# Attention block: the keys' half of the q-k-v projection first, the queries' half second

## The chip, the cores and the metric

The kernel runs on one core of a Trainium2 chip, in one launch. The metric is the device time in microseconds (us). The time before the change is the median of three runs. All numbers below are of the kernel before.

## The reference, cut to what matters

The model is a chain of two blocks on 256 tokens of width 1024: a first block (an attention with an index, a pooling mixer and a gathered feed-forward), then two layers of feed-forward, mixer, feed-forward. The mixer of the second layer is the one that is changed, a causal attention of 8 heads of 128. With 256 tokens there is a single block of keys, so that what is left of it is this:

```python
qkv = (h @ w_qkv).reshape(bsz, seq, 3, N_HEADS, HEAD_DIM_2)
q = rms_norm_2(qkv[:, :, 0], q_gain).astype(f32)
k = rms_norm_2(qkv[:, :, 1], k_gain).astype(f32)
v = qkv[:, :, 2].astype(f32)
q = partial_rope(q, cos, sin) * (HEAD_DIM_2 ** -0.5)
k = partial_rope(k, cos, sin)
s = where(causal, einsum('bqhd,bkhd->bqhk', q, k), -inf)
out = einsum('bqhk,bkhd->bqhd', softmax(s), v)
return out @ w_out
```

`rms_norm_2` divides each head of each token by the root of the mean of its squares (plus 1e-6) and multiplies by a gain per column; `partial_rope` turns the first 32 columns of a head.

## The kernel before, in words

Five engines each run their own list of instructions, and semaphores order them. Weights stream through a ring of four slots (`ring`, `NS = 4`): SyncE (SP) starts each load once the unit that used the slot before has been consumed (`unit_done`).

The projection to queries, keys and values is made of six parts m = 0 to 5, each of 512 columns (4 heads): 0 and 1 are the queries, 2 and 3 the keys, 4 and 5 the values. A part is loaded as two units (2m and 2m + 1), each with half of the 1024 rows of the contraction. A product in full float32 is made from three products of rounded parts, so each unit is split first: ScalarE casts it into `gu_hi` (`lead`, line 1835), then VectorE subtracts that from the unit into `gu_lo` (`trail`, line 1135). Both have two buffers, so `lead` of a unit waits for TensorE to be through with the unit two before it. TensorE's `qkv_pair` (line 947) waits for `trail` of its unit; a unit is 24 of its matmuls, a part 48.

When a part is done, ScalarE takes the first 128 tokens out of PSUM (`keep_first_tile`, line 2082) and VectorE the second 128 (`keep_second_tile`, line 1704). VectorE's loop over m = 0 to 3 (lines 1737 to 1748) is, in this order: `keep_second_tile(m)`, `trail` of unit 2m + 3, `turn_heads(m)` (square, sum and rotation, lines 1711 to 1722), `trail` of unit 2m + 4. So unit 2m + 4, the first of part m + 2, can be used by TensorE only when part m has been turned.

The order of the stage after the loop is written out by hand:

- VectorE forms the variances of queries and keys together (line 1747, 32 columns of `hstat`: 16 for the queries, 16 for the keys), ScalarE takes the root (line 2099), and VectorE refines its inverse in four small operations (`newton`, lines 1067 to 1070). Then it multiplies the two parts of the keys by their factors (line 1754, twice). The queries are not multiplied: their factor goes into the scale of the exponential (line 1762 and line 2114).
- TensorE, after part 4 (the first half of the values), transposes the heads two at a time (`head_transposes(i)`, line 975): i = 0 to 3 are the queries, once they are turned, and i = 4 to 7 the keys, once they are multiplied (`qk_ready`). The eight results go through four PSUM banks; ScalarE copies the even ones out (line 2090), VectorE the odd ones (line 1732), with the gains of the columns as factors (`mgain`). Transposes 4 to 7 need a bank back from 0 to 3.
- The logits (`moba_logits`, line 982) wait for all eight copies. VectorE adds the mask and takes the maximum for the first 128 tokens, then for the second (`moba_max`, lines 1777 to 1780); ScalarE's exponentials (line 2114), the shares (`moba_share`, line 1789), the transposed probabilities (line 991), the values (line 1000) and the output projection (line 591) follow. The last part of the values (units 10 and 11) lies between: its first half after the logits, its second after the first transposed probabilities.

GpSimd (POOL) has formed the products of the gains with the sines and cosines long before (`gain_rope`, lines 2236 and below).

Of the kernel before, what the change touches and what calls it, by code (L numbers as in the profile page):

```python
# [16 lines left out]
ALU = mybir.AluOpType  # L17
# [3 lines left out]
P = 128  # L21
# [106 lines left out]
def build(nc, a, out):  # L128
    ctx = ExitStack()
    with ctx:  # L130
# [139 lines left out]
        mkT = part(24576, MH, T)  # L270
        moT = part(6144, MH, T)
        MT_BANK = (0, 1, 6, 7)
        MPT_BANK = (0, 6, 2)


# [128 lines left out]
        def _(sp):  # L404
# [65 lines left out]
            load("s5out", 4)  # L470
            load_ffn(1)
            load_ffn(2)
            load("qkv", 12)
            load("mo", 4)
            load_ffn(3)

# [7 lines left out]
        def _(pe):  # L484
# [474 lines left out]
            for q in range(4):  # L959
                qkv_first(q)  # L960
            for k in range(2):
                mm = pe.transpose(PB[6][:, k * P:(k + 1) * P], rows[:, 3 * HD + k * MD:3 * HD + (k + 1) * MD], ident[:, :])
            mm.then_inc(mg_full, 1)
            for m in range(1, 5):
                if m >= 2:
# [82 lines left out]
        def _(dve):  # L1048
# [3 lines left out]
            def tell(ins, s):  # L1052

                ins.then_inc(s, 1)
                dve.wait_ge(s, count.up(s))
# [6 lines left out]
            def link(ins):  # L1062
                tell(ins, dve_link)
# [644 lines left out]
            def turn_heads(m):  # L1708

                z = qkv[:, :, 4 * m:4 * m + 4, :]  # L1710
                link(v.tensor_tensor(msq.rearrange("p (t h) d -> p t h d", t=TT), z, z, ALU.mult))
                link(v.tensor_reduce(hstat[:, 0, 8 * m:8 * m + 8], msq, AX_X, ALU.add))
                x1, x2 = z[:, :, :, 0:ROT], z[:, :, :, ROT:2 * ROT]
                c1, s2, c2, s1 = (gain_rope[:, 4 * (m // 2) + k, :].rearrange("p (t r) -> p t r", t=TT).unsqueeze(2)
                                  .broadcast_to([P, TT, 4, ROT]) for k in range(4))
                r = [mrt[:, k, :, :].rearrange("p (t h) r -> p t h r", t=TT) for k in range(4)]
                link(v.tensor_tensor(r[0], x1, c1, ALU.mult))
                link(v.tensor_tensor(r[1], x2, s2, ALU.mult))
                link(v.tensor_tensor(r[2], x2, c2, ALU.mult))
                link(v.tensor_tensor(r[3], x1, s1, ALU.mult))  # L1720
                link(v.tensor_tensor(x1, r[0], r[1], ALU.subtract))
                ins = v.tensor_tensor(x2, r[2], r[3], ALU.add)
                if m == 1:
                    tell(ins, qk_ready)
                else:
                    link(ins)

            def keep_turned(i):

                dve.wait_ge(mqT_full, i + 1)  # L1730
                dst = (mqT if i < 4 else mkT)[:, 2 * (i % 4):2 * (i % 4) + 2, :]
                tell(v.tensor_scalar(dst, PB[MT_BANK[i % 4]][:, :].rearrange("p (h q) -> p h q", h=2),
                                     mgain[:, i // 4:i // 4 + 1], None, ALU.mult), mqT_dve)

# [2 lines left out]
            for m in range(4):  # L1737
                keep_second_tile(m)
                trail("qkv", 2 * m + 3)
                dve.wait_ge(mq_act, m + 1)  # L1740
                turn_heads(m)
                if m == 0:
                    dve.wait_ge(mg_full, 1)
                    link(v.tensor_copy(mgain[:, :], PB[6][:, 0:2 * P].rearrange("p (a d) -> p a d", a=2)[:, :, 0]))
                    tell(v.memset(mgain[0:2 * ROT, :], 1.0), mg_ready)
                if m == 3:
                    tell(v.tensor_scalar(hstat[:, 0, :], hstat[:, 0, :], 1.0 / MD, EPS, ALU.mult, ALU.add), hvar_ready)
                trail("qkv", 2 * m + 4)
            dve.wait_ge(hroot_ready, 2)
            newton(hstat[:, 2, :], hstat[:, 1, :], hstat[:, 0, :], hstat[:, 3, :], dve_link)  # L1750
            for m in (2, 3):
                zk = qkv[:, :, 4 * m:4 * m + 4, :]
                rk = hstat[:, 2, 8 * m:8 * m + 8].rearrange("p (t h) -> p t h", t=TT)
                ins = v.tensor_tensor(zk, zk, rk.unsqueeze(3).broadcast_to([P, TT, 4, MD]), ALU.mult)
                if m == 3:
                    tell(ins, qk_ready)
                else:
                    link(ins)
            for i in (1, 3):
                keep_turned(i)  # L1760
            keep_second_tile(4)
            link(v.tensor_scalar(hstat[:, 3, 0:16], hstat[:, 2, 0:16], MD ** -0.5, None, ALU.mult))
            for i in (5, 7):
                keep_turned(i)
            trail("qkv", 11)
            dve.wait_ge(causal_ready, 1)

            def q_scale(t):
                return hstat[:, 3, 0:16].rearrange("p (m t h) -> p t m h", m=2, t=TT)[:, t, :, :]

            def moba_max(t):

# [46 lines left out]
        def _(act):  # L1819
# [3 lines left out]
            def tell(ins, sm):  # L1823
                ins.then_inc(sm, 1)
                act.wait_ge(sm, count.up(sm))
# [260 lines left out]
            def keep_turned(i):  # L2086

                act.wait_ge(mqT_full, i + 1)
                dst = (mqT if i < 4 else mkT)[:, 2 * (i % 4):2 * (i % 4) + 2, :]
                tell(s.activation(dst, PB[MT_BANK[i % 4]][:, :].rearrange("p (h q) -> p h q", h=2), ACT.Copy,  # L2090
                                  scale=mgain[:, i // 4:i // 4 + 1]), mqT_act)

            for m in range(4):
                lead("qkv", 2 * m + 2, unit_done, UNIT[("qkv", 2 * m)] + 1)
                keep_first_tile(m)
                lead("qkv", 2 * m + 3, unit_done, UNIT[("qkv", 2 * m + 1)] + 1)
            lead("qkv", 10, unit_done, UNIT[("qkv", 8)] + 1)
            act.wait_ge(hvar_ready, 2)
            tell(s.activation(hstat[:, 1, :], hstat[:, 0, :], ACT.Sqrt), hroot_ready)
            tell(s.activation(stat[:, 14:15], ones[:, 0:1], ACT.Exp), act_link)  # L2100
            act.wait_ge(mg_ready, 1)
            keep_turned(0)
# [6 lines left out]
            def moba_exps(t):  # L2109

                act.wait_ge(mnm_ready, t + 1)
                for h in range(MH):
                    at = 8 * (h // 4) + 4 * t + h % 4
                    tell(s.activation(mL[t][:, h, :], mL[t][:, h, :], ACT.Exp, bias=rmax[:, t, 1, h:h + 1],
                                      scale=hstat[:, 3, at:at + 1], accum_out=rmax[:, t, 2, h:h + 1]),
                         mexp_done if h == MH - 1 else act_link)
# [24 lines left out]
        def _(pool):  # L2141
# [68 lines left out]

            pool.wait_ge(w_ready, 16)
            for k in range(2):
                first = 3 * HD + k * MD
                for j, (c, o) in enumerate(((0, 0), (1, ROT), (0, ROT), (1, 0))):
                    ins = g.tensor_tensor(gain_rope[:, 4 * k + j, :].rearrange("p (t r) -> p t r", t=TT), rope[:, :, c, :],
                                          rows[:, first + o:first + o + ROT].unsqueeze(1).broadcast_to([P, TT, ROT]),
                                          ALU.mult)
                    if k and j == 3:
                        tell(ins, rope_ready)
                    else:  # L2220
                        link(ins)
# [102 lines left out]
```

## Time and profile before

| what | value |
|---|---|
| median of 3 runs | 2083.35 us |
| lowest and highest run | 2083.15 and 2084.73 us |
| the profiled execution's own time | 2083.29 us |
| its span, from the first to the last instruction | 2081.1 us |
| mean granted TensorE clock | 0.950 |
| busy share of the span: TensorE, VectorE, ScalarE, GpSimd | 87%, 70%, 27%, 20% |
| the stage that is changed, in the span | about 1764 to 1859 us |

Times in the rows further down are microseconds from the start of the span, unless marked ns. The granted clock is 1.00 at 2.4 GHz and 0.50 at 1.2 GHz. "Idle before" is the time for which an engine had nothing to do before an instruction, with an arrow to what ended it, as far as the profile can tell.

### The profile page before, as it was taken

Reading aid. Unit: us, or ns where it says so; the run is one execution under the profiler, and the core shown is the slowest. Engines: PE = TensorE matmul, PEld = TensorE weight load, DVE = VectorE, ACT = ScalarE, POOL = GpSimd, SP = SyncE. Lnnn points to the kernel's source line nnn. Section 1 sums busy time; section 2 is a strip of 40 time slices with the busy share of each in tenths; the row PEclk is TensorE's granted clock in tenths of the full one; section 3 lists DMA queues with packets and bytes.
Section 4 is the critical chain, followed back from the end, with each engine's and each line's share of the span. In section 5 each row is a group of like instructions: output and inputs, shape, how many; then the busy total and the mean of one; then the engine's idle time right before and its main releaser. Section 6 shows DMA issues by size and latency. Waiting matters only on the chain.

```text
span 2081.1 us, 24229 instructions
## 1 busy us (share of the span) xinstructions
PE 1805.4 (87%) x9196; PEld 1336.2 (64%) x9196; DVE 1455.9 (70%) x2770; ACT 563.1 (27%) x735; POOL 410.2 (20%) x350
## 2 busy tenths in 40 slices
PE   4999877787777777779999766899999999999999
PEld 3778553333333333339888755679998998767998
DVE  7974288888888888757777699245557556756555
ACT  2231021001101000015344100045436444435442
POOL 0010035444444444520000266200000000000000
PEclk9999989999899899999999998899999999999999
DMA  9742379999999999964444311245554554524553
GB/s 386 295 175 102 113 316 423 421 421 421 422 421 421 414 405 422 413 285 191 181 177 157 122 62 61 81 155 191 193 189 155 192 193 146 182 92 161 195 189 111
DMA packets 63851, 502.07 MB, mean 241 GB/s; under 512 B 7201, under 2 KB 7457, under 8 KB 11297
## 3 DMA queue, kind: packets, MB, share of 16 engines
q0 software_dynamic: 37008, 268.98, 31.3%
q1 hardware_dynamic: 25776, 229.40, 30.3%
q10 hardware_dynamic: 992, 2.74, 0.3%
q8 instruction: 42, 0.69, 0.1%
q14 instruction: 33, 0.26, 0.0%
HBM read 500.04 MB, written 1.05 MB: 241 GB/s over the span
## 4 chain that ended last, share of the span: by engine, by line
PE 56%; DVE 22%; DMA 14%; issue 5%; ACT 3%; POOL 1%; DVEq 0%; ACTq 0%
PE PB L825 19%; DMA arena<-in_uv,eidx 9%; PE PB L836 9%; PE PB L809 8%; DMA ring<-in_uv,eidx 4%; PE PB L591 4%; PE PB L655 3%; PE PB L541 2%; DVE arena L1477 2%; PE PB L947 2%; DVE arena L1686 2%; ACT gu_hi L2011 1%; PE PB L769 1%; DVE arena L1668 1%; DVE ring L1477 1%
## 5 line engine op out<-in xcount | busy, mean ns | idle before, releaser
L825 PE MATMUL PB<-h_hi,gu_hi 128*128 128x256 f32 x1344 | 378.0, 281 | 4.5 <-DVE gu_lo L1526 4.5
L809 PE MATMUL PB<-arena 128*128 128x512 f32 x604 | 295.4, 646 | 98.6 <-DVE arena L1488 98.6
L825 PE MATMUL PB<-h_hi,gu_lo 128*128 128x256 f32 x1344 | 376.9, 280 | 0.0
L825 PE MATMUL PB<-h_lo,gu_hi 128*128 128x256 f32 x1344 | 375.8, 280 | 0.0
L1526 DVE TENSOR_TENSOR gu_lo<-ring,gu_hi 128x2048 fp32r<-128x2048 f32 x85 | 194.9, 2293 | 158.4 <-ACT gu_hi L2011 158.1
L809 PEld LDWEIGHTS PB<-arena 128*128 128x128 f32 x604 | 121.6, 206 | 271.4 <-issue 143.2
L2189 POOL DMA_INDIRECT arena<-in_uv,eidx x193 | 225.0, 1166 | 345.0 <-PE PB L809 207.7
L1477 DVE CUSTOM_DVE_ANT_0 arena<-arena,XN 128x1024 f32<-128x1024 f32 x189 | 225.6, 1221 | 71.1 <-DMA arena<-in_uv,eidx 71.0
L825 PEld LDWEIGHTS PB<-h_hi,gu_hi 128*128 128x128 f32 x1344 | 254.1, 189 | 12.1 <-DVE gu_lo L1526 9.0
L825 PEld LDWEIGHTS PB<-h_lo,gu_hi 128*128 128x128 f32 x1344 | 252.0, 188 | 2.7
L825 PEld LDWEIGHTS PB<-h_hi,gu_lo 128*128 128x128 f32 x1344 | 252.7, 188 | 0.0
L2011 ACT CAST gu_hi<-ring 128x2048 fp32r<-128x2048 f32 x84 | 160.4, 1909 | 152.8 <-DVE a_lo L1548 152.7
L836 PE MATMUL PB<-dn_hi,a_hi 128*128 128x512 f32 x352 | 138.8, 394 | 0.1
L809 PE MATMUL PB<-ring,act_gs 128*128 128x512 f32 x168 | 96.8, 730 | 48.2 <-DVE act_gs L1488 48.2
L836 PE MATMUL PB<-dn_lo,a_hi 128*128 128x512 f32 x352 | 138.2, 393 | 0.0
L836 PE MATMUL PB<-dn_hi,a_lo 128*128 128x512 f32 x352 | 137.3, 390 | 0.0
L1989 ACT ACTIVATE gl<-dots 128x4 f32<-128x4 f32 x63 | 12.9, 205 | 449.5 <-DVE dots L1477 449.3
L1531 DVE TENSOR_TENSOR dn_lo<-ring,dn_hi 128x1024 fp32r<-128x1024 f32 x88 | 107.0, 1216 | 0.0
L809 PEld LDWEIGHTS PB<-ring,act_gs 128*128 128x128 f32 x168 | 37.4, 234 | 106.7 <-DVE act_gs L1488 64.4
L912 PE MATMUL PB<-arena 128*32 128x128 f32 x512 | 54.3, 344 | 58.1 <-POOL arena L2209 58.1
L1536 DVE TENSOR_TENSOR act_gs<-PB,XN 128x256 f32<-128x256 f32 x88 | 37.3, 424 | 93.5 <-PE PB L825 92.2
L2019 ACT ACTIVATE act_gs<-act_gs 128x256 f32<-128x256 f32 x88 | 36.9, 420 | 232.7 <-DVE act_gs L1536 232.7
(369 smaller groups left out, 3004.5 us busy)
## 6 DMA issues: line engine op xcount, KB each, us to landing
ring<-in_ffn SPq DMA_DIRECT2D x88, 1536.0 KB, 6.6
arena<-in_ada SPq DMA_DIRECT2D x23, 768.0 KB, 10.3
ring<-in_qkv SPq DMA_DIRECT2D x12, 1024.0 KB, 4.8
ring<-in_zg SPq DMA_DIRECT2D x8, 1024.0 KB, 6.8
ring<-in_s5b SPq DMA_DIRECT2D x8, 1024.0 KB, 4.8
ring<-in_ada SPq DMA_DIRECT2D x4, 1536.0 KB, 13.6
ring<-in_up SPq DMA_DIRECT2D x4, 1024.0 KB, 5.0
ring<-in_wo SPq DMA_DIRECT2D x4, 1024.0 KB, 4.8
```

What stands on the lines that cost most here:

```text
L541: mm = pe.matmul(PB[c][:, 0:T], lhsT=w_chunk(u, c, k), rhs=src[:, k, :], start=(k == 0), stop=(k == DC - 1))
L591: mm = pe.matmul(PB[2 + 2 * t + n][:, :], lhsT=src[:, k, t * P:(t + 1) * P], rhs=ring[:, u % NS, kk * D + n * 512:kk * D + (n + 1) * 512], ...
L655: mm = pe.matmul(PB[c][:, 0:T], lhsT=w_chunk(u, c, k), rhs=hT[:, k, :], start=(k == 0), stop=(k == DC - 1))
L809: mm = pe.matmul(PB[2 + 2 * t + h][:, :], lhsT=diag(n), rhs=uv[n % UVB][:, 1, h * 512:(h + 1) * 512], start=False, stop=False, skip_group_ ...
L825: mm = pe.matmul(PB[j % 2][:, b * T:(b + 1) * T], lhsT=w[:, j % 2, o:o + P], rhs=h[:, k, :], start=(k == 0 and m == 0), stop=(k == DC - 1 ...
L836: mm = pe.matmul(PB[2 + 2 * t + h][:, :], lhsT=x[:, j % 2, t * P:(t + 1) * P], rhs=w[:, j % 2, h * 512:(h + 1) * 512], start=False, stop=( ...
L912: mm = pe.matmul(PB[6 + i % 2][32 * j:32 * j + 32, 0:HALF], lhsT=CC[:, c, 4 * q + j, :], rhs=s5w[:, 4 + 4 * (i % 2) + o, j, :], start=Fals ...
L1477: v.tensor_tensor_reduce(out=u[:, 0, :], in0=u[:, 0, :], in1=XN[:, t, :], scale=1.0, scalar=0.0, op0=ALU.mult, op1=ALU.add, accum_out=dots ...
L1526: v.tensor_tensor(gu_lo[:, j % 2, :], ring[:, (u0 + j) % NS, 0:2 * D], gu_hi[:, j % 2, :].bitcast(F32), ALU.subtract).then_inc(gu_lo_done, 1)
L1531: v.tensor_tensor(dn_lo[:, j % 2, :], ring[:, (u0 + j) % NS, 2 * D:3 * D], dn_hi[:, j % 2, :].bitcast(F32), ALU.subtract).then_inc(dn_lo_d ...
L2011: s.copy(gu_hi[:, j % 2, :], ring[:, u % NS, 0:2 * D]).then_inc(gu_hi_done, 1)
L2189: g.indirect_dma_start(uv[j].rearrange("p a d -> p (a d)"), None, a["uv"], bass.IndirectOffsetOnAxis(ap=eidx[:, t, h * PK + i:h * PK + i + 1],
```

## The change

The keys are loaded and projected as parts 0 and 1, the queries as parts 2 and 3. The gains, the GpSimd products and the transposes follow that order. The variance, the root and its refinement are made once for each half, with 16 columns each: for the keys after part 1 (the multiplication of both parts of the keys stands there too, between `trail` of unit 6 and `keep_second_tile(2)`), for the queries after part 3, where the former one stood. Transposes 0 to 3 are now those of the keys, 4 to 7 those of the queries.

```diff
--- before.py
+++ after.py
@@ -270,6 +270,8 @@
         mkT = part(24576, MH, T)
         moT = part(6144, MH, T)
         MT_BANK = (0, 1, 6, 7)
+        QKV_PART = (2, 3, 0, 1, 4, 5)
+        GAIN_AT = (3 * HD + MD, 3 * HD)
         MPT_BANK = (0, 6, 2)
 
 
@@ -470,7 +472,10 @@
             load("s5out", 4)
             load_ffn(1)
             load_ffn(2)
-            load("qkv", 12)
+            for i in range(12):
+                u = UNIT[("qkv", i)]
+                sp.wait_ge(unit_done, u - NS + 1)
+                sp.dma_start(ring[:, u % NS, 0:PLAN[u][2]], a["qkv"][QKV_PART[i // 2] * 2 + i % 2]).then_inc(w_here[u % NS], 16)
             load("mo", 4)
             load_ffn(3)
 
@@ -959,7 +964,7 @@
             for q in range(4):
                 qkv_first(q)
             for k in range(2):
-                mm = pe.transpose(PB[6][:, k * P:(k + 1) * P], rows[:, 3 * HD + k * MD:3 * HD + (k + 1) * MD], ident[:, :])
+                mm = pe.transpose(PB[6][:, k * P:(k + 1) * P], rows[:, GAIN_AT[k]:GAIN_AT[k] + MD], ident[:, :])
             mm.then_inc(mg_full, 1)
             for m in range(1, 5):
                 if m >= 2:
@@ -1720,15 +1725,26 @@
                 link(v.tensor_tensor(r[3], x1, s1, ALU.mult))
                 link(v.tensor_tensor(x1, r[0], r[1], ALU.subtract))
                 ins = v.tensor_tensor(x2, r[2], r[3], ALU.add)
-                if m == 1:
+                if m == 3:
                     tell(ins, qk_ready)
                 else:
                     link(ins)
 
+            def head_vars(k):
+
+                var = hstat[:, 0, 16 * k:16 * k + 16]
+                tell(v.tensor_scalar(var, var, 1.0 / MD, EPS, ALU.mult, ALU.add), hvar_ready)
+
+            def head_roots(k):
+
+                dve.wait_ge(hroot_ready, 2 + k)
+                r, root, var, tmp_ = (hstat[:, n, 16 * k:16 * k + 16] for n in (2, 1, 0, 3))
+                newton(r, root, var, tmp_, dve_link)
+
             def keep_turned(i):
 
                 dve.wait_ge(mqT_full, i + 1)
-                dst = (mqT if i < 4 else mkT)[:, 2 * (i % 4):2 * (i % 4) + 2, :]
+                dst = (mkT if i < 4 else mqT)[:, 2 * (i % 4):2 * (i % 4) + 2, :]
                 tell(v.tensor_scalar(dst, PB[MT_BANK[i % 4]][:, :].rearrange("p (h q) -> p h q", h=2),
                                      mgain[:, i // 4:i // 4 + 1], None, ALU.mult), mqT_dve)
 
@@ -1743,30 +1759,31 @@
                     dve.wait_ge(mg_full, 1)
                     link(v.tensor_copy(mgain[:, :], PB[6][:, 0:2 * P].rearrange("p (a d) -> p a d", a=2)[:, :, 0]))
                     tell(v.memset(mgain[0:2 * ROT, :], 1.0), mg_ready)
-                if m == 3:
-                    tell(v.tensor_scalar(hstat[:, 0, :], hstat[:, 0, :], 1.0 / MD, EPS, ALU.mult, ALU.add), hvar_ready)
+                if m in (1, 3):
+                    head_vars(m // 2)
                 trail("qkv", 2 * m + 4)
-            dve.wait_ge(hroot_ready, 2)
-            newton(hstat[:, 2, :], hstat[:, 1, :], hstat[:, 0, :], hstat[:, 3, :], dve_link)
-            for m in (2, 3):
-                zk = qkv[:, :, 4 * m:4 * m + 4, :]
-                rk = hstat[:, 2, 8 * m:8 * m + 8].rearrange("p (t h) -> p t h", t=TT)
-                ins = v.tensor_tensor(zk, zk, rk.unsqueeze(3).broadcast_to([P, TT, 4, MD]), ALU.mult)
-                if m == 3:
-                    tell(ins, qk_ready)
-                else:
-                    link(ins)
+                if m == 1:
+                    head_roots(0)
+                    for part_ in (0, 1):
+                        zk = qkv[:, :, 4 * part_:4 * part_ + 4, :]
+                        rk = hstat[:, 2, 8 * part_:8 * part_ + 8].rearrange("p (t h) -> p t h", t=TT)
+                        ins = v.tensor_tensor(zk, zk, rk.unsqueeze(3).broadcast_to([P, TT, 4, MD]), ALU.mult)
+                        if part_:
+                            tell(ins, qk_ready)
+                        else:
+                            link(ins)
+            head_roots(1)
             for i in (1, 3):
                 keep_turned(i)
             keep_second_tile(4)
-            link(v.tensor_scalar(hstat[:, 3, 0:16], hstat[:, 2, 0:16], MD ** -0.5, None, ALU.mult))
+            link(v.tensor_scalar(hstat[:, 3, 16:32], hstat[:, 2, 16:32], MD ** -0.5, None, ALU.mult))
             for i in (5, 7):
                 keep_turned(i)
             trail("qkv", 11)
             dve.wait_ge(causal_ready, 1)
 
             def q_scale(t):
-                return hstat[:, 3, 0:16].rearrange("p (m t h) -> p t m h", m=2, t=TT)[:, t, :, :]
+                return hstat[:, 3, 16:32].rearrange("p (m t h) -> p t m h", m=2, t=TT)[:, t, :, :]
 
             def moba_max(t):
 
@@ -2086,17 +2103,23 @@
             def keep_turned(i):
 
                 act.wait_ge(mqT_full, i + 1)
-                dst = (mqT if i < 4 else mkT)[:, 2 * (i % 4):2 * (i % 4) + 2, :]
+                dst = (mkT if i < 4 else mqT)[:, 2 * (i % 4):2 * (i % 4) + 2, :]
                 tell(s.activation(dst, PB[MT_BANK[i % 4]][:, :].rearrange("p (h q) -> p h q", h=2), ACT.Copy,
                                   scale=mgain[:, i // 4:i // 4 + 1]), mqT_act)
 
+            def head_roots(k):
+
+                act.wait_ge(hvar_ready, 2 + k)
+                tell(s.activation(hstat[:, 1, 16 * k:16 * k + 16], hstat[:, 0, 16 * k:16 * k + 16], ACT.Sqrt), hroot_ready)
+
             for m in range(4):
                 lead("qkv", 2 * m + 2, unit_done, UNIT[("qkv", 2 * m)] + 1)
+                if m == 2:
+                    head_roots(0)
                 keep_first_tile(m)
                 lead("qkv", 2 * m + 3, unit_done, UNIT[("qkv", 2 * m + 1)] + 1)
             lead("qkv", 10, unit_done, UNIT[("qkv", 8)] + 1)
-            act.wait_ge(hvar_ready, 2)
-            tell(s.activation(hstat[:, 1, :], hstat[:, 0, :], ACT.Sqrt), hroot_ready)
+            head_roots(1)
             tell(s.activation(stat[:, 14:15], ones[:, 0:1], ACT.Exp), act_link)
             act.wait_ge(mg_ready, 1)
             keep_turned(0)
@@ -2110,7 +2133,7 @@
 
                 act.wait_ge(mnm_ready, t + 1)
                 for h in range(MH):
-                    at = 8 * (h // 4) + 4 * t + h % 4
+                    at = 16 + 8 * (h // 4) + 4 * t + h % 4
                     tell(s.activation(mL[t][:, h, :], mL[t][:, h, :], ACT.Exp, bias=rmax[:, t, 1, h:h + 1],
                                       scale=hstat[:, 3, at:at + 1], accum_out=rmax[:, t, 2, h:h + 1]),
                          mexp_done if h == MH - 1 else act_link)
@@ -2210,7 +2233,7 @@
 
             pool.wait_ge(w_ready, 16)
             for k in range(2):
-                first = 3 * HD + k * MD
+                first = GAIN_AT[k]
                 for j, (c, o) in enumerate(((0, 0), (1, ROT), (0, ROT), (1, 0))):
                     ins = g.tensor_tensor(gain_rope[:, 4 * k + j, :].rearrange("p (t r) -> p t r", t=TT), rope[:, :, c, :],
                                           rows[:, first + o:first + o + ROT].unsqueeze(1).broadcast_to([P, TT, ROT]),
```

## Rows read from the trace of the kernel before

**Rows 1.** The page's chain that ended last, shares of the span by engine.
```profile
PE 56%; DVE 22%; DMA 14%; issue 5%; ACT 3%; POOL 1%; DVEq 0%; ACTq 0%
```

**Rows 2.** Busy time by stretch: span of TensorE's parts 2 and 3, all engines.
```profile
core 0: us, PE busy (x) PEld busy (x) DVE busy (x) ACT busy (x) POOL busy (x), PEclk, DMA share, GB/s
1786.70:1798.70 12.00, 11.22 (x49) 9.13 (x50) 9.99 (x12) 4.50 (x3) 0.00 (x0) 1.00 0.52 175
1798.70:1810.10 11.40, 11.29 (x49) 8.81 (x47) 8.97 (x11) 4.58 (x4) 0.00 (x0) 1.00 0.56 185
```

**Rows 3.** Timeline of TensorE: start, length, line, output<-inputs, count, [idle before <-releaser].
```profile
1810.73 0.47 PE L947 MATMUL PB<-gu_hi,h_hi 128*128 128x512 f32 x1 [0.74 <-ACT arena L2082]
...
1821.96 1.91 PE L975 MATMUL PB<-ident,arena 128*128 128x128 f32 x16
1825.46 2.72 PE L975 MATMUL PB<-ident,arena 128*128 128x128 f32 x16 [1.60 <-DVE arena L1754]
1829.70 7.57 PE L982 MATMUL PB<-arena 128*128 128x128 f32 x32 [1.51 <-DVE arena L1732]
1836.92 0.58 PE L947 MATMUL PB<-gu_hi,h_hi 128*128 128x512 f32 x1
...
1844.32 1.10 PE L991 MATMUL PB<-ident,arena 128*128 128x128 f32 x8 [1.48 <-DVE arena L1789]
...
1851.33 1.97 PE L991 MATMUL PB<-ident,arena 128*128 128x128 f32 x16 [0.33 <-DVE arena L1789]
```

**Rows 4.** Timeline of VectorE between the loop and the logits.
```profile
1821.86 0.35 DVE L1067 RECIPROCAL hstat<-hstat 128x32 f32<-128x32 f32 x1
...
1822.92 2.48 DVE L1754 TENSOR_TENSOR arena<-arena,hstat 128x1024 f32<-128x1024 f32 x2
1825.44 1.54 DVE L1732 TENSOR_SCALAR arena<-PB,mgain 128x512 f32<-128x512 f32 x2
...
1828.01 1.54 DVE L1732 TENSOR_SCALAR arena<-PB,mgain 128x512 f32<-128x512 f32 x2
```

**Rows 5.** Timeline of VectorE in its loop, m = 2 and the start of m = 3.
```profile
1798.88 0.75 DVE L1704 TENSOR_SCALAR arena<-PB,stat 128x512 f32<-128x512 f32 x1 [0.50 <-PE PB L947]
1801.61 2.29 DVE L1135 TENSOR_TENSOR gu_lo<-ring,gu_hi 128x2048 fp32r<-128x2048 f32 x1 [1.98 <-ACT gu_hi L1835]
...
1808.29 2.29 DVE L1135 TENSOR_TENSOR gu_lo<-ring,gu_hi 128x2048 fp32r<-128x2048 f32 x1
...
1812.75 2.29 DVE L1135 TENSOR_TENSOR gu_lo<-ring,gu_hi 128x2048 fp32r<-128x2048 f32 x1 [1.51 <-ACT gu_hi L1835]
```

**Rows 6.** Timeline of ScalarE in the stage.
```profile
1804.50 1.91 ACT L1835 CAST gu_hi<-ring 128x2048 fp32r<-128x2048 f32 x1 [2.99 <-PE PB L947]
...
1819.65 0.23 ACT L2099 ACTIVATE hstat<-hstat 128x32 f32<-128x32 f32 x1 [1.10 <-DVE hstat L1747]
...
1822.67 0.69 ACT L2090 ACTIVATE arena<-PB,mgain 128x512 f32<-128x512 f32 x1 [1.28 <-PE PB L975]
...
1828.16 1.90 ACT L1835 CAST gu_hi<-ring 128x2048 fp32r<-128x2048 f32 x1
```

**Rows 7.** Busy time by stretch around the logits, then the logits' line alone; PEclk is granted.
```profile
1823.87:1827.23 3.36, 1.64 (x13) 1.40 (x14) 3.22 (x5) 1.59 (x3) 0.00 (x0) 1.00 0.63 268
1827.23:1834.05 6.82, 5.31 (x24) 4.81 (x22) 5.00 (x6) 2.59 (x2) 0.00 (x0) 0.50 0.01 4
...
1842.84:1844.32 1.48, 0.00 (x1) 0.01 (x1) 1.39 (x2) 1.39 (x5) 0.00 (x0) 1.00 0.41 50
...
1829.70:1834.05 4.35, 4.35 (x18) 4.22 (x19) 0.50 0.01 4
1834.05:1837.30 3.25, 3.22 (x15) 2.47 (x13) 1.00 0.00 0
```

**Rows 8.** Timeline of VectorE after the logits begin.
```profile
1830.16 2.29 DVE L1135 TENSOR_TENSOR gu_lo<-ring,gu_hi 128x2048 fp32r<-128x2048 f32 x1 [0.61 <-ACT gu_hi L1835]
...
1833.56 1.42 DVE L1777 TENSOR_TENSOR arena<-PB,arena 128x512 f32<-128x512 f32 x2 [1.11 <-PE PB L982]
...
1837.38 2.87 DVE L1777 TENSOR_TENSOR arena<-PB,arena 128x512 f32<-128x512 f32 x4 [0.94 <-PE PB L982]
```

## The prediction, made before the changed kernel was run

> **What bounds the kernel now.** I read the chain that ended last first: TensorE holds 56% of the span and VectorE 22% [rows 1], so an edit on VectorE counts only where VectorE, for a while, is the last to finish. Next I read the stretches of the stage: while TensorE works on parts 2 and 3, VectorE is busy for 9.99 of 12.00 us and 8.97 of 11.40 us, beside TensorE at the full clock (1.00) [rows 2]. The reader should see there that VectorE is almost a second bound inside the loop; what is pushed into it has some 2 us of room per part, not more.
>
> Then I followed the timelines. Part 4 starts on TensorE at 1810.73 after a stop of 0.74, put down to ScalarE's copy [rows 3]. I read another releaser: that part waits for `trail` of unit 8, which ran from 1808.29 to 1810.58 [rows 5], 0.15 us before the start. So a later `trail` of unit 8 moves part 4 one for one.
>
> After part 4 TensorE transposes the queries (1821.96, 16 transposes, 1.91 us), waits 1.60 us for the scaled keys, transposes those, waits 1.51 us for their copies, and starts the logits at 1829.70 [rows 3]. VectorE works through all of that without a pause: refining the root from 1821.86, scaling the keys from 1822.92, two copies from 1825.44, a value tile and the small scale in between, two more copies from 1828.01 to 1829.55 [rows 4]. From 1821.86 to the logits, VectorE is the bound.
>
> **The change part by part.** Removed from that bound: the scaling of the keys, 1825.44 - 1822.92 = 2.52 us [rows 4].
>
> Added to VectorE's loop, ahead of part 2's second tile: the refinement of the keys' root and the same 2.52 us of scaling; ahead of `trail` of unit 6 one small variance step, some 0.2 us. The 16-column refinement isn't in the trace. With 32 columns it took 1822.92 - 1821.86 = 1.06 us [rows 4]; half the columns cannot take more, and half of that, 0.53, is the lower end. Four tiny operations in a chain are mostly fixed time, so I take 1.0. Together 3.5 us behind that trail.
>
> Room in the loop: VectorE idles 0.50 us before 1798.88 and 1.98 before 1801.61 [rows 5]. It is free at 1798.38, with the variance step 1798.6; plus 3.5 it is 1802.1; the second tile (0.75) ends at 1802.85, and `trail` of unit 7 starts then instead of 1801.61: 1.24 us late. (With the root at 0.53 it is 0.8 late.) Who waits: TensorE ends the first half of part 3 at about 1804.4, as ScalarE's cast of unit 8 at 1804.50 was released by it [rows 6]. It needs unit 7 then, which comes at 1802.85 + 2.29 + 0.15 = 1805.3, a new stop of 0.9 us. Queued behind on VectorE, the turning of part 2 and `trail` of unit 8 also move by 1.24, to 1809.53 + 2.29 = 1811.8, and part 4 begins at 1811.97 instead of 1810.73.
>
> ScalarE's extra root (0.23 for 32 columns) comes after its cast of unit 6 and well before the tile at 1798.9; the former one needed no table load in front of it after casts and copies, as the 1.10 us before it are put down to the variance [rows 6]. I cost it at nothing; its cover is ScalarE's idleness (4.58 us busy in 11.40 [rows 2]), and without it its price is 0.23. SP issues the same twelve loads of the same size with the same waits, so nothing on its queue moves but the addresses; POOL makes the same eight products with the rows in another order, long before. Both at nothing.
>
> At the end: transposes start at 1821.96 + 1.24 = 1823.2. ScalarE's first copy began 0.71 us after the first transpose [rows 3, 6]; a group of transposes takes 1.91 / 4 = 0.48. So VectorE's copies 1 and 3 can start 1.19 and 2.15 us after, at 1824.4 and 1825.35. The queries' refinement, again 1.0, has run before that (`trail` of unit 10 ends about a microsecond later than 1821.9, and the chain ends near 1823.9): hidden under TensorE's transposes, and if that cover were gone it would cost up to 1.0. Copies of 0.78: 1825.35 to 1826.13 for copy 3; the tile and the small scale took 1828.01 - 1826.98 = 1.03, so 1827.15; two copies 1.56, so 1828.7; logits 0.15 later, 1828.85 instead of 1829.70. Of the 2.52 us removed, 0.85 is left: 1.24 goes to the late part 4 and about 0.4 to waiting for the first transposes.
>
> **The clock.** The logits ran 4.35 us at 0.50 and 3.25 us at 1.00 [rows 7]. The clock fell at 1827.23, after a stretch of 3.36 us in which TensorE was busy for only 1.64, and rose at 1834.05 [rows 7]. In the changed kernel the transposes stand closer: the queries' come right behind the keys', with gaps of about 0.2 us for banks, and only one stop of about 1.8 us is left before the logits (copy 3 gives the last bank back at 1826.13, so the last transposes end near 1827.0; the logits follow at 1828.85), where there were 1.60 and 1.51 with 2.72 us of transposes between [rows 3]. A stop of 1.48 us later on left the clock at 1.00 [rows 7]. My 1.8 lies close above that and well below the two stops together, so I take it that the clock holds. Then the 4.35 us take 2.2: the second logits reach VectorE at 1828.85 + (1837.38 - 1829.70) - 2.2 = 1834.35 [rows 3, 8]. VectorE comes a little later: ScalarE's cast of unit 11, at 1828.16 before [rows 6], comes near 1827.6, so `trail` of unit 11 starts at 1829.6 instead of 1830.16 [rows 8] and ends at 1831.9; the first maximum took 2.9 us from 1833.56, so the second starts at 1834.75 instead of 1837.38 [rows 8]. Gain 2.63. From there to the end of the stage every step follows that one (exponentials, shares, transposes, values), so all of it stays: 2083.29 - 2.6 = 2080.7 us, against the profiled execution's own time, which is 0.06 below the median of the runs; that makes no difference here.
>
> [...]
>
> **Rivals.** First, the clock falls before the logits as it did. For it: the same work in the same place, and 1.8 us of stop. Against it: half as much idleness. Then the second logits come 7.68 us after the first start, at 1836.53, and only 0.85 is left: 2082.4.
>
> Second, the loop swallows the new work, because ScalarE's cast or the root comes earlier than I count. For it: 2.48 us of room against 3.7. Then part 4 isn't late, the logits start at 1827.6, the second maximum follows `trail` of unit 11 at about 1833.5, a gain of 3.9: 2079.4.
>
> Third, slower: the clock falls elsewhere, in the stop between the first half of part 5 and the first transposed probabilities. That stop was 1.48 [rows 3]. The logits at full clock would let part 5 begin at 1828.85 + 7.22 - 2.2 = 1833.9 instead of 1836.92 [rows 3], 3.0 earlier, while the shares come 2.6 earlier, so it grows to 1.9. The one half-clock stretch of this stage lasted 6.82 us [rows 7] and so costs 3.4; TensorE has 0.33 to spare at 1851.33 [rows 3]; 3.1 against 2.6 is 0.5 slower, 2083.8. It decides once the half-clock stretch passes 2 x (2.6 + 0.33) = 5.9 us.
>
> **How the numbers follow.** Forecast 0.5, first rival 0.22, second 0.12, third 0.12, anything else 0.04. About 0.2%, 4.2 us, is what a measurement of this kernel can tell from no change: below 2079.2 is faster, above 2087.5 slower. All named cases lie within it; the second rival with a root at 0.53 and the refinement hidden touches its edge. So 0.09 faster, 0.86 same, 0.05 slower. The range takes in the second rival at its low side and the third at its high one: 2079.1 to 2084.1.
>
> **What would show it.** In the changed profile: two scalings of keys near 1799.6 to 1802.1; `trail` of unit 7 about 1.2 us after its old place; a new stop of TensorE of about 0.9 us in the middle of part 3; part 4 about 1.2 us later; 32 transposes almost without a gap; the logits 0.85 earlier and at clock 1.00, 5 us long instead of 7.57; the second maximum 2.6 us earlier. Wrong would be: part 4 on its old time (second rival), 0.50 over the logits (first), 0.50 over part 5 (third), or any change outside this stage.

## The result and the profile after the change

The changed kernel takes 2078.69 us (median of 22 runs, 2076.84 to 2084.05), the kernel before 2082.14 us in the same comparison (22 runs, 2078.96 to 2085.73). The ratio is 0.9985, with a 95% interval from 0.9978 to 0.9991: 1.9 to 4.6 us faster, by the medians 3.45 us. A second comparison gave 2078.30 (12 runs) against 2081.61 (23 runs), ratio 0.9990 (0.9981 to 0.9999). The forecast was 2080.7 us, in a range from 2079.1 to 2084.1, so the time lies 0.4 us under its lower end. The gain that was forecast, 2.6 us, lies inside the measured 1.9 to 4.6.

The profiled execution took 2078.64 us, with a span of 2076.8 us. The stage begins at 1762.44 instead of 1763.89, so 1.45 is to be added to its times before they are compared with those of before. The timeline of VectorE from the loop to the second maximum, of the changed kernel (answers to [rows 4, 5, 8]):

```profile
1797.06 0.25 DVE L1072 RECIPROCAL hstat<-hstat 128x16 f32<-128x16 f32 x1
...
1797.97 2.48 DVE L1770 TENSOR_TENSOR arena<-arena,hstat 128x1024 f32<-128x1024 f32 x2
1800.49 0.75 DVE L1709 TENSOR_SCALAR arena<-PB,stat 128x512 f32<-128x512 f32 x1
1801.28 2.29 DVE L1140 TENSOR_TENSOR gu_lo<-ring,gu_hi 128x2048 fp32r<-128x2048 f32 x1
...
1807.95 2.29 DVE L1140 TENSOR_TENSOR gu_lo<-ring,gu_hi 128x2048 fp32r<-128x2048 f32 x1
...
1822.75 1.62 DVE L1748 TENSOR_SCALAR arena<-PB,mgain 128x512 f32<-128x512 f32 x2 [0.55 <-PE PB L980]
...
1825.40 1.54 DVE L1748 TENSOR_SCALAR arena<-PB,mgain 128x512 f32<-128x512 f32 x2
1827.98 2.29 DVE L1140 TENSOR_TENSOR gu_lo<-ring,gu_hi 128x2048 fp32r<-128x2048 f32 x1 [1.04 <-ACT gu_hi L1852]
...
1833.09 2.87 DVE L1794 TENSOR_TENSOR arena<-PB,arena 128x512 f32<-128x512 f32 x4
```

The idle notes of 0.50 and 1.98 us are gone: refinement (0.91) and scaling (2.52) fill that room and run over, and the trail of unit 7 starts 1.12 us late (1801.28 + 1.45 against 1801.61). After the loop VectorE now waits for TensorE's first transposes (0.55); before, TensorE waited there for the scaled keys (1.60). The timeline of TensorE, of the changed kernel (answers to [rows 3]):

```profile
1803.62 0.49 PE L952 MATMUL PB<-gu_hi,h_hi 128*128 128x512 f32 x1 [0.52 <-DVE gu_lo L1140]
...
1810.39 0.47 PE L952 MATMUL PB<-gu_hi,h_hi 128*128 128x512 f32 x1 [0.92 <-DVE gu_lo L1140]
...
1821.60 3.99 PE L980 MATMUL PB<-ident,arena 128*128 128x128 f32 x32
1827.09 5.48 PE L987 MATMUL PB<-arena 128*128 128x128 f32 x32 [1.49 <-DVE arena L1748]
...
1840.03 1.09 PE L996 MATMUL PB<-ident,arena 128*128 128x128 f32 x8 [1.88 <-DVE arena L1806]
...
1847.04 1.97 PE L996 MATMUL PB<-ident,arena 128*128 128x128 f32 x16 [0.35 <-DVE arena L1806]
```

The reader should see the new stop in the middle of part 3, the 32 transposes without a gap, and logits of 5.48 us where there were 7.57. The stretches of the changed kernel show why the logits are shorter (columns as in [rows 2]):

```profile
1821.60:1825.60 4.00, 3.88 (x33) 3.40 (x31) 3.15 (x8) 3.09 (x5) 0.00 (x0) 1.00 0.69 236
1825.60:1827.09 1.49, 0.00 (x1) 0.03 (x1) 1.30 (x2) 1.46 (x2) 0.00 (x0) 1.00 0.19 77
1827.09:1832.60 5.51, 5.51 (x33) 5.09 (x34) 4.55 (x4) 0.79 (x1) 0.00 (x0) 1.00 0.02 3
```

The granted clock is 1.00 through transposes, stop and logits, where [rows 7] had 0.50.

In us from the first product of part 0:

| | forecast | before | after |
|---|---|---|---|
| part 4 starts | 48.08 | 46.84 | 47.95 |
| logits start | 64.96 | 65.81 | 64.65 |
| second maximum starts | 70.86 | 73.49 | 70.65 |
| first product of the output projection | 91.97 | 94.60 | 91.76 |

(The forecast's column is its times less 1763.89, the last row 94.60 less its 2.63.) The stage is 2.84 us shorter. The two spans differ by 4.3 us; the other 1.46 us lie ahead of the stage, where nothing was changed. The products on the gathered rows, first and last start, of the kernel before and then of the changed one:

```profile
L809 PE MATMUL PB<-arena x604: 592/592/1222, 298.0 to 931.2; 128*128 128x512 f32 x151
```

```profile
L814 PE MATMUL PB<-arena x604: 592/592/1222, 299.7 to 929.7; 128*128 128x512 f32 x151
```

They took 633.2 and 630.0 us, and began 1.7 us later in the changed kernel; the two differences together leave 1.5 us. In three profiles of each kernel they took 630.1 to 633.2 before and 630.0 to 632.3 after, so this is scatter.

### The profile page after: what moved, and what is told of

It reads as the page before. It is cut to its first block, busy times and chain, and to the rows that moved or that the text cites. A ratio compares the mean times of both kernels' runs of the same rounds, so it can differ in the third digit from the quotient of the medians.

```text
span 2076.8 us, 24237 instructions
## 1 busy us (share of the span) xinstructions
PE 1807.7 (87%) x9196; PEld 1335.5 (64%) x9196; DVE 1456.2 (70%) x2775; ACT 563.4 (27%) x736; POOL 411.9 (20%) x350
## 4 chain that ended last, share of the span: by engine, by line
PE 56%; DVE 21%; DMA 14%; issue 5%; ACT 3%; POOL 1%; SPq 0%; DVEq 0%; ACTq 0%
PE PB L830 19%; DMA arena<-in_uv,eidx 9%; PE PB L841 9%; PE PB L814 8%; DMA ring<-in_uv,eidx 4%; PE PB L596 4%; DVE arena L1482 3%; PE PB L660 3%; PE PB L546 2%; DVE arena L1691 2%; PE PB L952 2%; PE PB L774 1%; ACT gu_hi L2028 1%; PE PB L856 1%; DVE arena L1673 1%
## 5 line engine op out<-in xcount | busy, mean ns | idle before, releaser
L814 PE MATMUL PB<-arena 128*128 128x512 f32 x604 | 309.3, 671 | 103.4 <-DVE arena L1493 103.4
L814 PEld LDWEIGHTS PB<-arena 128*128 128x128 f32 x604 | 126.1, 214 | 286.1 <-issue 150.9
L814 PE MATMUL PB<-ring,act_gs 128*128 128x512 f32 x168 | 85.9, 659 | 36.9 <-DVE act_gs L1493 36.9
L2032 ACT CAST dn_hi<-ring 128x1024 fp32r<-128x1024 f32 x88 | 92.3, 1048 | 5.9 <-PE PB L841 5.6
```

The costliest lines, as they stand in the source:

```text
L814: mm = pe.matmul(PB[2 + 2 * t + h][:, :], lhsT=diag(n), rhs=uv[n % UVB][:, 1, h * 512:(h + 1) * 512], start=False, stop=False, skip_group_ ...
L2032: s.copy(dn_hi[:, j % 2, :], ring[:, (u0 + j) % NS, 2 * D:3 * D]).then_inc(dn_hi_done, 1)
```

## The experiments

Two distances are used: the **stage**, from the first product of part 0 to the first product of the output projection, and the **stretch**, which begins earlier, at the end of TensorE's last product of the feed-forward ahead (1757.12 before, 1755.68 after), and so holds the norm and the transposes in between. The stage is told here by the timeline; the expectations took it from the chain, which counts the first product of the output projection 0.17 later (94.77 and 91.93).

**The two kernels again (before_look1, before_look2, after_look1, after_look2; no edit).** Is the gain the same in other executions, and what scatters?

> The kernel before, unchanged, once more. Stage = from the first product of part 0 to the first product of the output projection; it was 94.77 us before the change and 91.93 after. Theory (the 3.45 us of the medians are the stage's 2.84 and chance in the gathered feed-forward): the stage is 94.8 again within 0.2, the stretch after it 222.4, and only the stretch of the gathered rows (633.2 us in the one profile, 630.0 in the other) moves by some us. Rival (the stage itself scatters, through the clock): the stage moves by 1 us or more between executions of the same kernel.

> The changed kernel, unchanged, once more. Theory: stage 91.9 within 0.2, logits at clock 1.00, gathered stretch anywhere from 628 to 636. Rival (the clock's fall before the logits depends on chance): now and then the logits run at 0.50, 7.5 us long instead of 5.5, and the stage is 93.6.

> The kernel before, unchanged, a third profile. Theory (in each execution the stops of this kernel bring the clock down in one place or another, by chance of when the stop falls): stage 94.6 with one fall of the clock in it, 92.5 without any, 96.7 with two. Rival (it always falls once): 94.6.

> The changed kernel, unchanged, a third profile and five more rounds. Theory: stage 91.76 where the clock holds, 93.9 where it falls at the stage's start. In the rounds about 3 us below the kernel before (2.8 of the stage and some tenths of chance); rival (there is a gain outside the stage too): 4 us or more, and the stretch from the gathered rows to the stage shorter than 832.7 by more than a microsecond.

| execution | feed-forward to part 0 | stage | stretch | clock at 0.50 |
|---|---|---|---|---|
| before, first profile | 6.77 | 94.60 | 101.37 | transposes and logits, 6.8 us |
| before_look1 | 7.41 | 94.65 | 102.06 | ahead of part 0 and into it, 10.2 us |
| before_look2 | 6.76 | 94.54 | 101.30 | transposes and logits |
| after, first profile | 6.76 | 91.76 | 98.52 | nowhere |
| after_look1 | 7.42 | 91.76 | 99.18 | ahead of part 0 only |
| after_look2 | 7.40 | 91.74 | 99.14 | ahead of part 0 only |

The stage's length repeats within 0.1 us, as the theory had it, but in before_look1 that is luck: its clock fell in another place, at nearly the same cost. Its busy time by stretch:

```profile
1757.97:1768.18 10.21, 8.50 (x27) 7.08 (x28) 7.51 (x19) 5.15 (x11) 0.00 (x0) 0.50 0.21 88
...
1825.70:1831.30 5.60, 2.19 (x16) 1.73 (x17) 5.21 (x8) 3.60 (x5) 0.00 (x0) 1.00 0.37 157
1831.30:1836.80 5.50, 5.49 (x33) 5.09 (x34) 4.92 (x5) 0.37 (x1) 0.00 (x0) 1.00 0.01 3
```

Here the clock fell in the stop of 2.90 us ahead of the transposes before part 0, and part 0 took 2.2 us more; around the second transposes TensorE stood still for 1.59 and 1.91 us, no less than in the first profile (1.60 and 1.51), and the clock held. So a fall follows the same stops in one execution and not in another: each profile of the kernel before has one fall, in one of two places. In the changed kernel the fall ahead of part 0 ended before part 0 began; TensorE alone, in after_look1 (us, PE busy, PEclk, DMA share, GB/s):

```profile
1760.00:1761.00 1.00, 1.00 (x6) 0.50 0.95 401
...
1763.00:1764.00 1.00, 0.09 (x1) 1.00 0.00 0
```

The mean of the stretch is 101.6 before and 98.95 after, 2.6 us apart.

One more thing repeats: the time of an execution less its span is 2.19, 2.23 and 2.22 us for the kernel before and 1.84, 1.79 and 1.77 for the changed one. Over the runs of the two comparisons whose span is on record it is 2.12 to 2.24 before (23 runs) and 1.74 to 1.85 after (34). So 0.4 us of the gain lies outside the span, where no row shows anything.

**TensorE kept busy in the kernel before (before_filled).** Is the fall ahead of the logits due to the stops, and what is it worth?

```diff
             for i in range(4):
                 head_transposes(i)
+            pe.wait_ge(mq_act, 4)
+            pe.wait_ge(mq_dve, 4)
+            for _ in range(6):
+                clear(4)
             pe.wait_ge(qk_ready, 3)
...
                 head_transposes(i)
+            for _ in range(5):
+                clear(5)
             pe.wait_ge(mqT_act, 4)
```

> The kernel before, with 6 products of zeros into a free bank behind the queries' transposes and 5 behind the keys', where TensorE stood still. Theory (the clock fell because of the two stops, and 2 us of the change's gain are the clock's): granted clock 1.00 all through the logits, these 5.3 to 5.6 us instead of 7.57, the start of the logits unmoved within 0.3, the stage about 92.7 (2.1 shorter). Rival (VectorE sets the second maximum whatever the clock): stage 94.8, unmoved. Second rival (the fall is not due to the stops): clock still 0.50 over part of the logits.

The timeline of TensorE in before_filled:

```profile
1822.98 1.64 PE L530 MATMUL PB<-zeros 128*128 128x512 f32 x6
1824.81 2.32 PE L975 MATMUL PB<-ident,arena 128*128 128x128 f32 x16 [0.19 <-DVE arena L1760]
1826.88 1.40 PE L530 MATMUL PB<-zeros 128*128 128x512 f32 x5
1829.04 5.48 PE L982 MATMUL PB<-arena 128*128 128x128 f32 x32 [0.76 <-DVE arena L1738]
```

The logits start 65.79 us after the stage's start (65.81 before), take 5.48 us at clock 1.00, and the stage is 92.50 us, 2.10 shorter. So the second maximum does move with the clock: the first rival of this expectation falls. That the filling itself held the clock is not shown by this run alone: its clock had fallen ahead of part 0, as in before_look1, which then held 1.00 over the logits without filling.

**The scaling back behind the loop (scaling_back).** One part of the change undone, the order kept.

```diff
                 if m == 1:
                     head_roots(0)
-                    for part_ in (0, 1):
-                        zk = ...
+            for part_ in (0, 1):
+                zk = ...
...
-            pe.wait_ge(qk_ready, 2)
+            pe.wait_ge(qk_ready, 3)
             for i in range(4):
                 head_transposes(i)
```

> Order and roots of the changed kernel, but the two multiplications of the keys stand behind the loop again. Theory (late part 4 is the price of the new work in the loop, the clock a gain of its own): part 4 is back on its old time, 46.8 us after the stage's start instead of 47.95; the logits start 66.2 us after it (before 65.8, after 64.65); if they run at clock 1.00 the stage is 93.7, if at 0.50 it is 95.2. Rival (only moving the multiplication counts, the clock has no part): stage 94.8 to 95.2 at either clock.

The timeline of TensorE in scaling_back:

```profile
1806.58 0.47 PE L952 MATMUL PB<-gu_hi,h_hi 128*128 128x512 f32 x1 [0.70 <-DVE gu_lo L1140]
...
1820.28 4.05 PE L980 MATMUL PB<-ident,arena 128*128 128x128 f32 x32 [2.33 <-DVE arena L1770]
1826.20 7.11 PE L987 MATMUL PB<-arena 128*128 128x128 f32 x32 [1.86 <-DVE arena L1748]
```

Part 4 is back on its old time (46.90 after the stage's start), the logits start at 66.52 (66.2 expected), the clock fell in them, and the stage is 94.86, between the two values for 1.00 and 0.50, as only part of the logits ran slow. So the order of the halves without the scaling in the loop brings nothing (the logits start 0.71 later than before), and the late part 4 comes from the scaling in the loop. This run does not speak on the clock, as both theories allowed about 95.

**More work in the loop (loop_later, loop_later_filled).** The suspected price, increased.

```diff
                     for part_ in (0, 1):
...
+                    link(v.tensor_tensor(msq, msq, msq, ALU.max))
```

> The changed kernel with one more VectorE operation of 1.22 us (the maximum of a scratch tile with itself) behind the multiplication of the keys. Theory (in the loop each microsecond beyond VectorE's idleness moves part 4, and with it the end of the stage, one for one): stop in the middle of part 3 1.8 instead of 0.52, part 4 at 49.2 instead of 47.95, logits at 65.9, stage 93.0. Rival (the tail of the stage has its own slack, as VectorE waits 0.55 us for the first transposes and 1.04 for the cast of unit 11): part 4 late by 1.25, stage less than 0.6 longer.

The stop in the middle of part 3 was 1.79 us, but the stage was 97.47 us, neither theory's value. Busy time by stretch in loop_later:

```profile
1806.00:1809.80 3.80, 3.80 (x11) 3.01 (x10) 3.53 (x9) 0.00 (x0) 0.00 (x0) 0.55 0.38 162
1830.00:1834.00 4.00, 4.00 (x19) 3.68 (x18) 3.53 (x4) 0.00 (x0) 0.00 (x0) 0.57 0.02 4
```

The clock fell behind the new stop, over part 3, and again over the logits; it had also fallen over part 0. The same kernel was therefore run with the stops filled as in the next experiment, and with these two more:

```diff
                 for q in range(4):
                     qkv_pair(m, q)
+                    if m == 3 and q in (1, 3):
+                        for _ in range(6 if q == 1 else 3):
+                            clear(0)
```

> The changed kernel with the extra 1.22 us operation in the loop, filled as the two kernels before, and with 6 products of zeros in the stop of part 3 and 3 before part 4, so that the clock can hold. Theory (each microsecond too much in the loop moves the end one for one): clock 1.00, from the feed-forward's last product to the output projection 98.51 + 1.25 = 99.76 us, part 4 at 49.2 after the stage's start. Rival (the tail has slack of its own): part 4 at 49.2 but less than 99.1 in all.

Part 4 started at 49.22 and the stretch was 99.79 us with no clock below 1.00: one for one, 1.27 us at part 4 and 1.28 in the stretch for 1.25 of work. The tail has no slack of its own.

**The scaling in two rounds, and the stops filled (spread, spread_look2, after_filled, spread_filled).** Can the late part 4 be had back, and the clock be held?

```diff
+            def scale_keys(part_):
...
             for m in range(4):
                 keep_second_tile(m)
+                if m == 3:
+                    scale_keys(1)
                 trail("qkv", 2 * m + 3)
...
                 if m == 1:
                     head_roots(0)
-                    for part_ in (0, 1):
...
+                    scale_keys(0)
```

> The changed kernel, with the keys' second part multiplied one round of the loop later, before the trail of unit 9, where VectorE stood still. Theory (part 4 is late only because the work is put in one place): the stops of TensorE in the middle of part 3 (0.52) and before part 4 (0.92) go back to 0 and 0.75; part 4 starts 46.9 us after the stage's start instead of 47.95, the logits 63.6 instead of 64.65, and the stage is 90.7 us instead of 91.76 if the clock holds over the logits. Rival (VectorE is full in the loop, moving work inside it changes nothing): part 4 stays at 47.9 and the stage at 91.8. In the time, 1 us is a 0.05% that five rounds hardly show.

> The kernel with the keys' multiplication in two rounds, unfilled, a second profile. Theory: part 4 46.9 us after the stage's start if the clock does not fall over part 0 (the first profile had it fall there and again after the 1.88 us stop, which cost 2.2 and 1.0); without any fall the stage is 90.7. Rival (its earlier second maximum always ends in a fall over part 5): 91.7 or more.

In spread the stop in part 3 is gone, the one before part 4 is 0.69, and part 4 and the logits come at 49.08 and 65.77, both 2.19 late because the clock fell over part 0; less that, 46.89 and 63.58, as expected. Yet the stage was 93.87. Busy time by stretch in spread:

```profile
1757.98:1768.20 10.22, 8.46 (x27) 7.09 (x28) 7.55 (x19) 5.14 (x11) 0.00 (x0) 0.50 0.22 91
1827.00:1840.00 13.00, 11.51 (x63) 9.71 (x61) 11.58 (x14) 7.44 (x19) 0.00 (x0) 1.00 0.08 33
1843.30:1846.70 3.40, 3.40 (x10) 2.66 (x9) 0.85 (x2) 3.24 (x11) 0.00 (x0) 0.50 0.33 137
```

Behind the stop of 1.88 us before the first transposed probabilities the clock fell over part 5 and cost 1.0 us: the prediction's third rival, in another kernel. In spread_look2 part 4 came at 46.92 without any correction, but the clock fell over part 5 again (logits at 63.61, stage 91.75); TensorE alone:

```profile
1841.00:1842.00 1.00, 1.00 (x4) 0.50 0.00 0
```

In the changed kernel the same stop, 1.88 or 1.89, was followed by 1.00 in all three profiles. The time of spread was 2079.42 us (12 runs), ratio to before 0.9984 (0.9975 to 0.9992).

```diff
+            for _ in range(11):
+                clear(7)
             transposes_plain(N_MOBA)
+            for _ in range(5):
+                clear(2)
...
                 head_transposes(i)
+            pe.wait_ge(mq_act, 4)
+            pe.wait_ge(mq_dve, 4)
+            for _ in range(5):
+                clear(5)
...
             for q in (0, 1):
                 qkv_pair(5, q)
+            pe.wait_ge(mL_done, 2)
+            for _ in range(7):
+                clear(0)
```

> The changed kernel with products of zeros into free banks where TensorE stands still: 11 before the first transposes of the stage, 5 before part 0, 5 before the logits, 7 before the first transposed probabilities. Measured from TensorE's last product of the feed-forward ahead of it to the first product of the output projection, which was 101.4, 102.1 and 101.3 us in three profiles of the kernel before and 98.5, 99.2 and 99.1 in three of the changed one. Theory (what differs between executions here is where the clock falls): no granted clock below 1.00 in this stretch, 98.5 us again. Rival (the fall at the stage's start is not due to TensorE's stop): 0.50 near its first transposes once more, 99.1 or more.

> The kernel with the keys' multiplication in two rounds of the loop, with the same filling. Theory: clock 1.00 throughout, 98.5 - 1.07 = 97.45 us from the feed-forward's last product to the output projection; in the time some 4 us below the kernel before, and 1 us below the changed one. Rival (as for the filling alone): 0.50 somewhere, 98 us or more.

The stretch is 98.51 us in after_filled and 97.46 in spread_filled. Busy time of spread_filled over its whole stretch:

```profile
1754.40:1784.00 29.60, 28.61 (x130) 22.38 (x129) 20.88 (x34) 12.05 (x18) 0.00 (x0) 1.00 0.45 157
1784.00:1820.00 36.00, 34.58 (x151) 27.68 (x152) 32.83 (x46) 15.41 (x14) 0.00 (x0) 1.00 0.51 175
1820.00:1851.86 31.86, 30.74 (x192) 26.48 (x191) 21.66 (x27) 19.18 (x44) 0.00 (x0) 1.00 0.30 100
```

The clock is 1.00 throughout, as in the other two kernels that were filled over the stretch. Of the ten profiles without any filling (three of before, three of the changed kernel, two of spread, loop_later, scaling_back) nine had a fall in the stretch, all but the first of the changed kernel. The times are 2078.76 us for after_filled (11 runs, ratio 0.9986, 0.9977 to 0.9995) and 2077.65 us for spread_filled (11 runs, ratio 0.9982, 0.9973 to 0.9991). spread_filled is the shortest in the stretch and in the median, 1.1 us under after_filled in the same comparison, but the intervals overlap: the microsecond is shown in the trace, not in the time.

## Why the prediction was right and where it was wrong

**The step that failed** is the base and the range, not the stage. "2083.29 - 2.6 = 2080.7 us, against the profiled execution's own time, which is 0.06 below the median of the runs; that makes no difference here": it did. Three runs had put the kernel before at 2083.35; 22 put it at 2082.14, and they lie between 2078.96 and 2085.73. The range took in the unknown costs of the change and nothing for what the rest of the kernel scatters. With 2082.14 as its base the same sum gives 2079.5. Of the 2.01 us between forecast and result, 1.15 are the base (2083.29 - 2082.14), 0.24 the stage (2.84 instead of the 2.6 of the sum), 0.4 the time outside the span, and the remaining 0.2 is within what the interval leaves open. The 0.4 is a change outside the stage, which the prediction named as a sign of being wrong; it had no term for it.

**The loop.** The mechanism was as forecast and each term a little too large: refinement 0.91 instead of 1.0, trail of unit 7 late by 1.12 instead of 1.24, part 4 by 1.11 instead of 1.24. The new stop was forecast at 0.9; the trace notes 0.52 from the modelled end of the product before it, and against products at their usual 0.23 the second half of part 3 starts 0.68 late. scaling_back and loop_later_filled show that the lateness is the price of the work in the loop, one for one. The second rival, a loop that swallows it all, did not happen; spread shows what it would have needed.

**The end of the stage.** The logits start 1.16 us earlier, 0.85 forecast; the trail of unit 11 comes 0.73 earlier, 0.56 forecast; it then sets the maxima, so the second comes 2.84 earlier, 2.63 forecast. From there everything followed rigidly, as the prediction had it.

**The clock.** It held over the logits in all three profiles of the changed kernel, as forecast, and the share is clear from before_filled: without the fall the old order takes 92.50, so 2.10 us of the 2.84 go with the fall and 0.74 with the scaling moved into the loop. The stop itself was 1.49 us, not 1.8. But the reason given, that 1.8 us of stop lies close to the 1.48 that did no harm, is not borne out: in before_look1 stops of 1.59 and 1.91 did no harm either, and in spread one of 1.88 did. So the largest term of the gain came true for a reason that the runs do not bear out, and that is in part luck. The Trainium skill's "TensorE: Matmul & The Clock Gate", section "HAM oscillation", tells of a kernel whose every burst of matmuls starts throttled, behind a wait for a DMA that is longer than any stop here. Behind the shorter stops of this case the trace has both (0.50 in spread from 1843, 1.00 in before_look1 from 1831). Which stop it is that costs differs between executions of one kernel, as far as these profiles show. The first rival did not occur in the changed kernel; the third did not either, though its stop of 1.9 did (1.88), and it occurred in spread.

**ScalarE, SP, POOL** at nothing: the two roots took 0.21 and 0.22 us, the first with ScalarE idle for 2.44 us behind it, and no table load stands ahead of either.

**What stays open:** the 0.4 us outside the span, which came with every kernel built on the changed one and is not explained; and the 0.2 left of the medians' difference. Why a fall follows the same stop in one execution and not in the next was not tried further.

## What to carry to other kernels

Before a change of a few microseconds is forecast in absolute time, look how far the unchanged kernel scatters from run to run: here three runs close together were 1.2 us above the median of 22. Work moved into an almost full engine paid here with its overrun, one for one, at the next hand-over; cut into pieces that fit the idle notes, the overrun was gone (part 4 at 46.92 in spread_look2). And where TensorE stands still between bursts, look at the granted clock in several profiles before giving its loss a fixed place.

## What the runs showed of the hardware that was not expected

The same stop of TensorE was followed by a clock of 0.50 in some executions of one kernel and by 1.00 in others: the stops of 1.5 to 1.9 us ahead of the logits by 0.50 in two of three profiles of the kernel before, and the stop of 2.9 us ahead of part 0 by 0.50 in three of the six of both kernels. The granted clock stayed at 0.50 for 3.4 us in spread's part 5, for 6.8 in the first profile of before, and for 10.2 around the start of part 0 in three executions (before_look1, spread, loop_later), so that a fall has no fixed price: 1.0, 2.1 and 2.2 us of the stage in these. With products of zeros in the stops it stayed up: in the three kernels filled over the whole stretch, one profile each, no granted clock below 1.00 was seen in it, against a fall in nine of the ten unfilled profiles.
